# A mixture-of-experts decoder step: w_down dealt eight rows to a partition and loaded a whole expert at a time

## The chip, the cores and the metric

The kernel runs on one core of one Trainium2 chip. The metric is the device time of one execution in microseconds; the time of a kernel is the median of its runs. The profile is of one execution, and its times are counted from the first instruction of the program.

## The reference

One layer of a decoder trunk for 272 prompt positions (16 of them learned meta tokens) and 8 samples, model width 1024, all in float32:

```
h = rms_norm(x) * g_mix
u_pool, c_gate, b_gate, v, gate_logits = split(h @ w_in)          # 1024 -> 4096
x += (sig(g_a) * pooling_mixer(u_pool) + sig(g_b) * conv_mixer(c_gate, b_gate, v)) @ w_o
t = rms_norm(x) * g_ffn
gates, experts = softmax(top_4(t @ w_router + b_router))          # 32 experts
for e in experts:
    hgu  = t[rows of e] @ w_gu[e] + b_gu[e]                       # 1024 -> 2048
    gate = min(hgu[:, :1024], 7);  up = clip(hgu[:, 1024:], -7, 7)
    act  = gate * sigmoid(1.702 * gate) * (up + 1)
    x[rows of e] += row_gate * (act @ w_down[e] + b_down[e])      # 1024 -> 1024
y = rms_norm(x) * g_final
```

Each expert has 8 MB of w_gu and 4 MB of w_down, and each is used once. The prompt's meta rows are dropped from the output; the last rows of the pooling and convolution inputs are returned too.

## The kernel before

**First stage (to about 175 us).** The mixers: w_in is read in 16 blocks through slots of `gu_ring`, split into a high and a low part, and multiplied three ways (line 971); then the branches (1002), w_o (1029 to 1038), the router, and the ranks of the tokens in each expert. Small rows (biases, states, scales) are loaded by the sync queue with `load_rows` (383) and turned by TensorE in `turn_small_rows` (936), between the fourth and the fifth chunk of the input product. `bgu_rows` holds b_gu as 128 rows of 512 and is turned with four transposes (944 to 946); `keep_small_rows` (1371) copies the result into `bias_gu`.

**Experts.** The loops go over the 32 experts. An expert has 64 slots. TensorE does for expert i: `gate_up` (1209: 8 rows k of four products, two halves h of the columns side by side in the array, 512 columns each), between them the scatter of expert i-2 (1188); then `way_back` and `gather` for the next expert, then `down` of expert i-1 (1243: eight rows f of two products), then `turn` of expert i (1260), which turns gate and up into columns, 4 j x 128 columns for each half. VectorE and ScalarE add biases, make the activation `actT` and keep results.

**Which row lies where.** `turn` reads column 4p + j of each half of 512 into partition p. So row f = 4h + j of `actT` holds, in partition p, activation 512h + 4p + j, and the w_down rows are dealt the same way: in each half of 512 rows, four rows in a row to a partition.

**Buffers and loads.** `gu_ring` holds the w_gu of two experts (16 MB), `down_ring` the w_down of one (4 MB). All weights are loaded from the sync queue (SP), in an order written out by hand (lines 380 to 596); a wait in that queue holds all that is behind it. `gu_used` counts rows of `gate_up` that are done (8 an expert), `down_used` pairs of rows of `down` (4 an expert). w_gu comes as two loads of 4 MB an expert (`item_half` and `load_half`, 32 KB for each partition in one run) or as four of 2 MB (`item_gu` and `load_gu`, 16 KB in a run; experts 2 and 3 and the last ones). w_down comes as two loads of 2 MB, each 16 KB for a partition in one run (`item_down`, 481, and `load_down`, 440):

```python
def item_down(i, e):
    for h in range(2):
        sp.wait_ge(down_used, 4 * i + (2 * h - 2))
        load_down(e, h, True)
```

`item_down` serves experts 2 to 29; experts 0 and 1 are loaded in smaller pieces around the first stage (`load_first_rows`, `load_down`), experts 30 and 31 in pieces of 1 MB and 512 KB (`down_rows`, 577). `down` waits for `down_landed[0]` before row 0 and for `down_landed[1]` before row 4.

The order of the loads changes along the way. For experts 2 to 8 both gate-up halves of expert i+2 stand ahead of the down load of i. Then (519 to 532) only the first half of i+2 stands ahead, with the second half of i+1; between the down loads of experts 8 and 9 there is one gate-up half. From line 533 on both halves of i+1 stand ahead of the down load of i, and between the down loads of experts 19 and 20 there is one half again.

Of the kernel before, what the change touches and what calls it, by code (L numbers as in the profile page):

```python
# [14 lines left out]
P = 128  # L15
D = 1024
KT = D // P
HALF = 512
CH = HALF // P
# [6 lines left out]
E, TOPK = 32, 4  # L26
SLOTS = 64
# [26 lines left out]
def build(nc, x_prompt, x_sample, state_pool, state_conv, meta_tokens, g_mix, w_in, w_pool_grp, pool_scale,  # L54
          w_pool_up, w_conv, w_conv_out, w_o, g_ffn, w_router, b_router, w_gu, b_gu, w_down, b_down, g_final,
          y_prompt, y_sample, new_pool_prompt, new_conv_prompt, new_pool_sample, new_conv_sample):
    with ExitStack() as ctx:
# [32 lines left out]
        down_ring = sb("down_ring", [P, KT, D])  # L90
# [9 lines left out]
        ident = sb("ident", [P, P])  # L100
# [4 lines left out]
        XgT = sb("XgT", [P, KT, SLOTS])  # L105
# [22 lines left out]
        PS = ctx.enter_context(nc.psum_tensor("PS", [P, 8, HALF], F32))  # L128
# [19 lines left out]
        low = gu_ring[:, KT:2 * KT, :].rearrange("p k n -> p (k n)")  # L148
# [8 lines left out]
        cbT = low[:, 12992:14048].rearrange("p (k t) -> p k t", t=TOK)  # L157
        mT = low[:, 14336:16384].rearrange("p (k t) -> p k t", t=PROMPT)

        bgu_rows = low[:, 6656:6656 + HALF]  # L160
        pool_rows = low[0:SAMPLE * PBUF, 8704:9216]
        conv_rows = low[0:SAMPLE * CBUF, 9216:9728]
        param_rows = low[0:16, 9728:9856]
# [75 lines left out]
        rows_landed = sem("rows_landed")  # L239
# [76 lines left out]
        down_landed = [sem(f"down_landed{h}") for h in range(2)]  # L316
# [62 lines left out]
        def _(sp):  # L379
# [1 line left out]
                sp.dma_start(Y[:, t, :], x_prompt[0, P * t:P * t + P, :]).then_inc(x_landed[t], 16)  # L381

            def load_rows():
                for c in range(CH):
                    sp.dma_start(bgu_rows[E * c:E * c + E, :], b_gu[0, :, HALF * c:HALF * c + HALF]
                                 ).then_inc(rows_landed, 16)
                sp.dma_start(pool_rows, state_pool[0].rearrange("b r d -> (b r) d")).then_inc(rows_landed, 16)
                sp.dma_start(conv_rows, state_conv[0].rearrange("b r d -> (b r) d")).then_inc(rows_landed, 16)
                sp.dma_start(param_rows[0:4, :], pool_scale[0].rearrange("(k p) -> k p", p=P)).then_inc(rows_landed, 16)
                sp.dma_start(param_rows[4:16, :], w_conv[0].rearrange("w (k p) -> (w k) p", p=P)  # L390
                             ).then_inc(rows_landed, 16)
                sp.dma_start(gffn_rows, g_ffn[0].rearrange("(m c) -> m c", c=HALF)).then_inc(rows_landed, 16)
# [14 lines left out]
                             ).then_inc(wo_landed[h], 16)  # L407

            def load_first_rows(e, rows, js, signal):
                src = w_down[0, e, 0:HALF, :].rearrange("(p j) n -> p j n", j=CH)  # L410
                sp.dma_start(rows, src[:, js, :]).then_inc(signal, 16)

            load_first_rows(0, down_beside[:], slice(0, 2), beside_landed)
# [23 lines left out]
                             ).then_inc(gu_landed[CH * parity + 2 * h], 16)  # L437
                sp.sem_inc(gu_landed[CH * parity + 2 * h + 1], 16)

            def load_down(e, h, dynamic):  # L440
                rows = slice(HALF * h, HALF * h + HALF)
                src = w_down[0, bass.ds(e, 1), rows, :].rearrange("a (p j) n -> (a p) (j n)", j=CH) \
                    if dynamic else w_down[0, e, rows, :].rearrange("(p j) n -> p (j n)", j=CH)
                sp.dma_start(down_ring[:, CH * h:CH * h + CH, :].rearrange("p j n -> p (j n)"), src
                             ).then_inc(down_landed[h], 16)


            load_wo(0)
# [13 lines left out]
                load_row(1, 1, k)  # L462
            sp.wait_ge(wo_high_read[0], 1)
            sp.wait_ge(wo_split, 2)
            load_down(0, 1, False)
            sp.wait_ge(wo_done, 3)
            load_first_rows(0, down_ring[:, 2:4, :], slice(2, 4), down_landed[0])
            load_first_rows(1, down_ring[:, 0:1, :], slice(0, 1), next_landed)
# [10 lines left out]
            load_first_rows(1, down_ring[:, 1:2, :], slice(1, 2), next_landed)  # L479

            def item_down(i, e):
                for h in range(2):
                    sp.wait_ge(down_used, 4 * i + (2 * h - 2))
                    load_down(e, h, True)

            def item_gu(i, e, parity, chunks=range(CH)):
                for m in chunks:
# [15 lines left out]
            sp.wait_ge(down_used, 2)  # L503
            load_first_rows(1, down_ring[:, 2:4, :], slice(2, 4), down_landed[0])
            sp.wait_ge(down_used, 4)
            load_down(1, 1, False)
            item_half(4, 4, 0)
            item_down(2, 2)
            with sp.Fori(0, AHEAD - 1) as pair:
# [65 lines left out]
                load_row(E - 1, 1, k, last_rows[k - CH])  # L575

            def down_rows(e, first, n):
                h, j = divmod(first, CH)
                return w_down[0, e, HALF * h:HALF * h + HALF, :].rearrange("(p j) n -> p j n", j=CH)[:, j:j + n, :]

            for q in range(CH):
                sp.wait_ge(down_used, 4 * before + (q - 3))
# [329 lines left out]
        def _(pe):  # L912
# [21 lines left out]
                warm(WARM[1 + t])  # L934

            def turn_small_rows():
                pe.wait_ge(rows_landed, 144)
                nc.tensor.transpose(PS[:, 4, 8:24], param_rows, ident[0:16, 0:16])
                by_r = gffn_rows.rearrange("m (p r) -> m r p", r=CH)
                for q in range(CH):  # L940
                    last = nc.tensor.transpose(PS[:, 4, 24:32].rearrange("p (m r) -> p r m", r=CH)[:, q, :], by_r[:, q, :],
                                               ident[0:2, 0:2])
                last.then_inc(rows_turned, 1)
                for j in range(CH):
                    last = nc.tensor.transpose(PS[:, 5, P * j:P * j + P],
                                               bgu_rows.rearrange("e (p j) -> e j p", j=CH)[:, j, :], ident[:])
                last.then_inc(rows_turned, 1)
                n = SAMPLE * PBUF
                for c in range(CH):
                    last = nc.tensor.transpose(PS[:, 6, n * c:n * c + n], pool_rows[:, P * c:P * c + P], ident[0:n, 0:n])  # L950
                last.then_inc(rows_turned, 1)
                n = SAMPLE * CBUF
                for c in range(CH):
                    last = nc.tensor.transpose(PS[:, 7, n * c:n * c + n], conv_rows[:, P * c:P * c + P], ident[0:n, 0:n])
                last.then_inc(rows_turned, 1)
# [253 lines left out]
            def gate_up(i, u, landed, two_before, between=None):  # L1209

                by_halves = type(i) is int and i == 0
                pe.wait_ge(*((first_half_ready, 1) if by_halves else (xg_ready, i + 1)))
                for k in range(KT):
                    if by_halves and k == CH:
                        pe.wait_ge(xg_ready, 1)
                    if between and k >= CH:
                        pe.wait_ge(last_rows[k - CH], 16)
                    elif k % 2 == 0:
                        by_row = 16 if k == 0 and u == 0 and two_before is not None else 0
                        pe.wait_ge(gu_landed[CH * u + k // 2], landed + by_row)  # L1220
                    w = gu_ring[:, KT * u + k, :]
                    for b in range(2):
                        for h in range(2):
                            last = mm(PS[SLOTS * h:SLOTS * h + SLOTS, b, :], XgT[:, k, :],  # L1224
                                      w[:, D * b + HALF * h:D * b + HALF * h + HALF],
                                      start=(k == 0), stop=(k == KT - 1))
                    last.then_inc(gu_used, 1)
                    if two_before is not None and k in (2, 4, 6):
                        scatter_item(two_before, k // 2 - 1)
                    if between and k in between:  # L1230
                        way_back(*between[k])
# [114 lines left out]
        def _(v):  # L1346
# [24 lines left out]
            def keep_small_rows():  # L1371
# [5 lines left out]
                                      ).then_inc(rows_kept, 1)  # L1377
                for b in range(2):
                    nc.vector.tensor_copy(bias_gu[:, :, b, :, :].rearrange("p e j h -> p h j e"),
                                          PS[:, 5, :].rearrange("p (j b h e) -> p b h j e", j=CH, b=2, h=2)[:, b, :, :, :]  # L1380
                                          ).then_inc(rows_kept, 1)

            done()
# [456 lines left out]
```

## Time and profile before

| | us |
|---|---|
| median of 3 runs | 1087.83 (1087.73 to 1089.01) |
| the profiled execution | 1088.68 |
| its span, from first to last instruction | 1087.0 |
| TensorE busy | 1054.4 (97%) |
| VectorE busy | 466.1 (43%) |
| ScalarE busy | 174.2 (16%) |
| granted TensorE clock, mean share | 0.997 |
| bytes read from memory | 431.10 MB |

PE is TensorE, PEld its weight loads, DVE VectorE, ACT ScalarE, POOL GpSimd, SP the sync queue. A matmul's end is modelled, and matmuls overlap, so TensorE's busy share is an upper bound of its use. A name such as L1255 is line 1255 of the kernel above. An issue of a load is the moment at which the queue sends it off; the landing is when all of it has arrived.

### The profile page before, as it was taken

Reading aid. Unit: us, or ns where it says so; the run is one execution under the profiler, and the core shown is the slowest. Engines: PE = TensorE matmul, PEld = TensorE weight load, DVE = VectorE, ACT = ScalarE, POOL = GpSimd, SP = SyncE. Lnnn points to the kernel's source line nnn. Section 1 sums busy time; section 2 is a strip of 40 time slices with the busy share of each in tenths; the row PEclk is TensorE's granted clock in tenths of the full one; section 3 lists DMA queues with packets and bytes.
Section 4 is the critical chain, followed back from the end, with each engine's and each line's share of the span. In section 5 each row is a group of like instructions: output and inputs, shape, how many; then the busy total and the mean of one; then the engine's idle time right before and its main releaser. Section 6 shows DMA issues by size and latency. Waiting matters only on the chain.

```text
span 1087.0 us, 17190 instructions
## 1 busy us (share of the span) xinstructions
PE 1054.4 (97%) x7085; PEld 517.7 (48%) x7085; DVE 466.1 (43%) x780; ACT 174.2 (16%) x296; POOL 11.6 (1%) x23
## 2 busy tenths in 40 slices
PE   8999999999999999999999999999999999999996
PEld 7999975444444444344444333333443334433332
DVE  5577665333333333333333333333333333333335
ACT  5445533100000000000000000000000000000012
POOL 1000100000000000000000000000000000000000
PEclk9999999999999999999999999999999999999998
DMA  9872899999999999999999999999999999999995
GB/s 293 289 227 107 317 402 369 429 383 434 429 432 432 429 429 434 429 426 437 430 423 432 432 428 433 437 426 430 430 432 437 429 423 427 432 427 430 426 420 212
DMA packets 46748, 432.64 MB, mean 398 GB/s; under 512 B 3508, under 2 KB 20676, under 8 KB 25849
## 3 DMA queue, kind: packets, MB, share of 16 engines
q1 hardware_dynamic: 45483, 431.04, 95.4%
q10 hardware_dynamic: 1238, 1.22, 0.4%
q8 instruction: 19, 0.31, 0.1%
q14 instruction: 8, 0.07, 0.0%
HBM read 431.10 MB, written 1.39 MB: 398 GB/s over the span
## 4 chain that ended last, share of the span: by engine, by line
PE 65%; DMA 33%; DVE 1%; issue 0%; SPq 0%; ACT 0%; ACTq 0%; DVEq 0%
PE PS L1224 24%; DMA down_ring<-in_w_down_dram 18%; PE PS L1255 16%; DMA gu_ring<-in_w_gu_dram 14%; PE PS L971 9%; PE PS L1141 3%; PE PS L1002 2%; PE PS L1191 2%; PE PS L1193 1%; PE PS L1239 1%; PE PS L1265 1%; PE PS L1237 1%; PE PS L1038 1%; PE PS L1269 1%; PE PS L1029 1%; PE PS L1031 1%
## 5 line engine op out<-in xcount | busy, mean ns | idle before, releaser
L1224 PE MATMUL PS<-gu_ring,XgT 128*64 128x512 f32 x2048 | 469.7, 599 | 7.6 <-DMA gu_ring<-in_w_gu_dram 7.6
L1224 PEld LDWEIGHTS PS<-gu_ring,XgT 128*64 128x64 f32 x2048 | 134.8, 136 | 270.0 <-issue 246.8
L1255 PE MATMUL PS<-down_ring,actT 128*64 128x512 f32 x984 | 219.9, 596 | 9.8 <-DMA down_ring<-in_w_down_dram 9.7
L1716 DVE TENSOR_TENSOR Y<-PS,Y 128x1024 f32<-128x1024 f32 (+1 forms) x96 | 117.0, 1220 | 225.9 <-PE PS L1193 221.8
L1255 PEld LDWEIGHTS PS<-down_ring,actT 128*64 128x64 f32 x984 | 67.3, 137 | 137.3 <-issue 118.8
L1754 DVE SCALAR_TENSOR_TENSOR y_low<-PS,slot_gate,y_high 128x512 fp32r<-128x512 f32 x31 | 23.3, 750 | 227.2 <-ACT y_high L852 227.2
L864 ACT ACTIVATE work<-PS 128x512 f32<-128x512 f32 x31 | 18.5, 597 | 439.6 <-PE PS L1224 439.6
L971 PE MATMUL PS<-h_high,win_high 128*128 128x264 f32 (+2 forms) x256 | 71.2, 287 | 0.0
L971 PE MATMUL PS<-h_low,win_high 128*128 128x264 f32 (+2 forms) x256 | 70.9, 286 | 0.2 <-DVE h_low L1410 0.2
L971 PE MATMUL PS<-h_high,win_low 128*128 128x264 f32 (+2 forms) x256 | 71.0, 286 | 0.0
L852 ACT ACTIVATE y_high<-PS,slot_gate 128x512 fp32r<-128x512 f32 x31 | 21.3, 687 | 277.1 <-PE PS L1255 277.1
L1141 PEld LDWEIGHTS PS<-pick,XP 128*128 128x128 bf16 x1768 | 63.7, 119 | 0.8 <-issue 0.8
L1141 PE MATMUL PS<-pick,XP 128*128 128x64 bf16 x1768 | 64.0, 197 | 0.0
L1191 PEld LDWEIGHTS PS<-y_high,spread 64*128 64x128 f32 x180 | 16.7, 183 | 73.0 <-issue 73.0
L1652 DVE TENSOR_TENSOR XgT<-PS,params 128x512 f32<-128x512 f32 x31 | 21.4, 692 | 66.7 <-PE PS L1141 66.7
L971 PEld LDWEIGHTS PS<-h_high,win_high 128*128 128x128 f32 x256 | 47.5, 189 | 0.4 <-issue 0.2
L971 PEld LDWEIGHTS PS<-h_low,win_high 128*128 128x128 f32 x256 | 47.3, 188 | 0.5 <-DVE h_low L1410 0.4
L1405 DVE TENSOR_TENSOR win_low<-gu_ring,win_high 128x2048 fp32r<-128x2048 f32 x15 | 34.4, 2293 | 30.4 <-ACT win_high L667 30.4
L971 PEld LDWEIGHTS PS<-h_high,win_low 128*128 128x128 f32 x256 | 47.3, 188 | 0.1
L1731 DVE TENSOR_TENSOR work<-PS,bias_gu 128x512 f32<-128x512 f32 x64 | 44.0, 687 | 3.3 <-PE PS L1269 2.7
L1191 PE MATMUL PS<-y_high,spread 64*128 64x512 f32 x180 | 45.1, 498 | 0.0
L1193 PE MATMUL PS<-y_low,spread 64*128 64x512 f32 x180 | 35.5, 391 | 0.0
(244 smaller groups left out, 784.7 us busy)
## 6 DMA issues: line engine op xcount, KB each, us to landing
gu_ring<-in_w_gu_dram SPq DMA_DIRECT2D x44, 4096.0 KB, 28.0
down_ring<-in_w_down_dram SPq DMA_DIRECT2D x58, 2048.0 KB, 20.5
gu_ring<-in_w_gu_dram SPq DMA_DIRECT2D x29, 2048.0 KB, 29.1
gu_ring<-in_w_gu_dram SPq DMA_DIRECT2D x22, 1024.0 KB, 10.7
gu_ring<-in_w_in_dram SPq DMA_DIRECT2D x16, 1024.0 KB, 9.6
down_ring<-in_w_down_dram SPq DMA_DIRECT2D x6, 1024.0 KB, 23.0
gu_ring<-in_w_down_dram SPq DMA_DIRECT2D x3, 1024.0 KB, 27.0
down_ring<-in_w_pool_up_dram SPq DMA_DIRECT2D x1, 2048.0 KB, 11.7
```

Source lines behind the costliest of these rows:

```text
L971: return mm(PS[:, n % 4, 0:COLS - lo], w[:, k, P * (n % 2):P * (n % 2) + P], h[:, k, lo:COLS], start=first, stop=final)
L1002: last = mm(PS[:, 4 + n % 4, 0:TOK], of(w, k, m), x[:, k, :], start=(k == 0 and part == 0), stop=(k == CH - 1 and part == 2))
L1141: last = mm(rows if rows is not None else PS[:, 5, SLOTS * k:SLOTS * k + SLOTS], XP[:, part, HALF * m:HALF * m + HALF].rearrange("t (p r) ...
L1191: mm(PS[:, 6 + h, :], spread[rows, t, :], y_high[rows, :], start=True, stop=False)
L1193: last = mm(PS[:, 6 + h, :], spread[rows, t, :], y_low[rows, :], start=False, stop=True)
L1224: last = mm(PS[SLOTS * h:SLOTS * h + SLOTS, b, :], XgT[:, k, :], w[:, D * b + HALF * h:D * b + HALF * h + HALF], start=(k == 0), stop=(k = ...
L1255: last = mm(PS[SLOTS * h:SLOTS * h + SLOTS, bank, :], acts[:, f % 4, f // 4, :], weights[:, f, HALF * h:HALF * h + HALF], start=(f == 0), ...
L1405: tt(win_low[:, b % WIN_SLOTS, :], gu_ring[:, b % WIN_SLOTS, :], win_high[:, b % 2, :].bitcast(F32), ALU.subtract).then_inc(win_ready, 1)
L1652: tt(XgT[:], PS[:, 5, :].rearrange("p (k s) -> p k s", k=KT), g_ffn_cols.unsqueeze(2).to_broadcast([P, KT, SLOTS]), ALU.mult).then_inc(xg_ ...
L1716: tt(Y[rows, t, :].rearrange("p (h n) -> p h n", h=2), PS[rows, bank:bank + 2, :], Y[rows, t, :].rearrange("p (h n) -> p h n", h=2), ALU.a ...
L1731: tt(hgu[:, HALF * b:HALF * b + HALF].rearrange("p (c s) -> p c s", s=SLOTS), PS[:, 2 + b, :].rearrange("p (c s) -> p c s", s=SLOTS), bias ...
L1754: stt(y_low[:], PS[:, bank, :], gate[:], y_high[:].bitcast(F32), ALU.mult, ALU.subtract).then_inc(low_ready, 1)
```

## The change

Activation row f = 4h + j now holds, in partition p, activation 8p + 4h + j: the w_down rows are dealt eight in a row to a partition over all 1024 rows. To make `turn` produce that, a gate-up product of half h reads the columns 8q + 4h + j (q 0 to 127, j 0 to 3), groups of four in every eight, in place of 512 neighbours, and writes them side by side as before. b_gu is loaded as 64 rows of 1024 and turned with eight transposes. With eight rows to a partition, an expert's w_down is one run of 32 KB for each partition, and `load_all_down` loads it in one transfer; `item_down` waits once, for the end of the product before. The transfer counts on `down_landed[0]`, and the queue itself counts up `down_landed[1]`.

```diff
-        bgu_rows = low[:, 6656:6656 + HALF]
+        bgu_rows = low[0:2 * E, 6656:6656 + D]
...
-                for c in range(CH):
-                    sp.dma_start(bgu_rows[E * c:E * c + E, :], b_gu[0, :, HALF * c:HALF * c + HALF]
-                                 ).then_inc(rows_landed, 16)
+                for b in range(2):
+                    sp.dma_start(bgu_rows[E * b:E * b + E, :], b_gu[0, :, D * b:D * b + D]).then_inc(rows_landed, 16)
...
-                src = w_down[0, e, 0:HALF, :].rearrange("(p j) n -> p j n", j=CH)
+                src = w_down[0, e, :, :].rearrange("(p f) n -> p f n", f=KT)
...
-            def load_down(e, h, dynamic):
-                rows = slice(HALF * h, HALF * h + HALF)
-                src = w_down[0, bass.ds(e, 1), rows, :].rearrange("a (p j) n -> (a p) (j n)", j=CH) \
-                    if dynamic else w_down[0, e, rows, :].rearrange("(p j) n -> p (j n)", j=CH)
-                sp.dma_start(down_ring[:, CH * h:CH * h + CH, :].rearrange("p j n -> p (j n)"), src
+            def load_down(e, h):
+                sp.dma_start(down_ring[:, CH * h:CH * h + CH, :],
+                             w_down[0, e, :, :].rearrange("(p f) n -> p f n", f=KT)[:, CH * h:CH * h + CH, :]
                              ).then_inc(down_landed[h], 16)
+
+            def load_all_down(e):
+                src = w_down[0, bass.ds(e, 1), :, :].rearrange("a (p f) n -> (a p) (f n)", f=KT)
+                sp.dma_start(down_ring[:, :, :].rearrange("p f n -> p (f n)"), src).then_inc(down_landed[0], 16)
+                sp.sem_inc(down_landed[1], 16)
...
             def item_down(i, e):
-                for h in range(2):
-                    sp.wait_ge(down_used, 4 * i + (2 * h - 2))
-                    load_down(e, h, True)
+                sp.wait_ge(down_used, 4 * i)
+                load_all_down(e)
...
             def down_rows(e, first, n):
-                h, j = divmod(first, CH)
-                return w_down[0, e, HALF * h:HALF * h + HALF, :].rearrange("(p j) n -> p j n", j=CH)[:, j:j + n, :]
+                return w_down[0, e, :, :].rearrange("(p f) n -> p f n", f=KT)[:, first:first + n, :]
...
-                pe.wait_ge(rows_landed, 144)
+                pe.wait_ge(rows_landed, 112)
...
-                for j in range(CH):
-                    last = nc.tensor.transpose(PS[:, 5, P * j:P * j + P],
-                                               bgu_rows.rearrange("e (p j) -> e j p", j=CH)[:, j, :], ident[:])
+                for f in range(KT):
+                    last = nc.tensor.transpose(PS[:, 5, 2 * E * f:2 * E * f + 2 * E],
+                                               bgu_rows.rearrange("e (p f) -> e f p", f=KT)[:, f, :],
+                                               ident[0:2 * E, 0:2 * E])
...
-                            last = mm(PS[SLOTS * h:SLOTS * h + SLOTS, b, :], XgT[:, k, :],
-                                      w[:, D * b + HALF * h:D * b + HALF * h + HALF],
+                            last = mm(PS[SLOTS * h:SLOTS * h + SLOTS, b, :].rearrange("s (q j) -> s q j", j=CH), XgT[:, k, :],
+                                      w[:, D * b:D * b + D].rearrange("p (q h j) -> p h q j", h=2, j=CH)[:, h, :, :],
                                       start=(k == 0), stop=(k == KT - 1))
...
-                                          PS[:, 5, :].rearrange("p (j b h e) -> p b h j e", j=CH, b=2, h=2)[:, b, :, :, :]
+                                          PS[:, 5, :].rearrange("p (h j b e) -> p b h j e", j=CH, b=2, h=2)[:, b, :, :, :]
```

## Rows read from the trace of the kernel before

**Rows 1.** The page: TensorE's busy time; DMA share (tenths) and GB/s in 40 slices.
```profile
PE 1054.4 (97%) x7085; PEld 517.7 (48%) x7085; DVE 466.1 (43%) x780; ACT 174.2 (16%) x296; POOL 11.6 (1%) x23
...
DMA  9872899999999999999999999999999999999995
GB/s 293 289 227 107 317 402 369 429 383 434 429 432 432 429 429 434 429 426 437 430 423 432 432 428 433 437 426 430 430 432 437 429 423 427 432 427 430 426 420 212
```
**Rows 2.** The page: the chain that ended last, by engine.
```profile
PE 65%; DMA 33%; DVE 1%; issue 0%; SPq 0%; ACT 0%; ACTq 0%; DVEq 0%
```
**Rows 3.** The same chain in order of time, middle: start us, us, what.
```profile
411.91 25.35 DMA down_ring<-in_w_down_dram
437.30 3.65 PE PS L1255 x16
...
461.37 7.02 PE PS L1255 x32
...
488.81 7.02 PE PS L1255 x32
...
606.74 25.34 DMA down_ring<-in_w_down_dram
632.13 3.68 PE PS L1255 x16
...
661.34 3.68 PE PS L1255 x16
```
**Rows 4.** Timeline of TensorE, late: start us, us, instruction, count, [idle before <-releaser].
```profile
993.04 1.94 PE L1224 MATMUL PS<-gu_ring,XgT 128*64 128x512 f32 x8 [0.43 <-DMA gu_ring<-in_w_gu_dram]
...
1022.40 1.94 PE L1224 MATMUL PS<-gu_ring,XgT 128*64 128x512 f32 x8 [0.42 <-DMA gu_ring<-in_w_gu_dram]
...
1029.72 7.09 PE L1255 MATMUL PS<-down_ring,actT 128*64 128x512 f32 x32
...
1037.90 3.65 PE L1224 MATMUL PS<-gu_ring,XgT 128*64 128x512 f32 x16
1041.98 1.94 PE L1224 MATMUL PS<-gu_ring,XgT 128*64 128x512 f32 x8 [0.42 <-DMA gu_ring<-in_w_gu_dram]
...
1072.97 1.94 PE L1255 MATMUL PS<-gu_ring,work 128*64 128x512 f32 x8
```
**Rows 5.** Weight loads of transposes at L931 (packed), L1056 (every fourth column): ns min/median/max.
```profile
L931 PEld LDWEIGHTS PS<-ident,gu_ring x24: 133/140/230, 8.7 to 12.6; 128*128 128x128 f32 x16, 24*128 24x128 f32 x8
...
L1056 PEld LDWEIGHTS PS<-ident,Y x16: 196/208/218, 159.4 to 168.9; 128*128 128x128 f32 x16
```
**Rows 6.** Timeline of the sync queue: first issue us, us to the last one's end, count.
```profile
228.40 8.83 SPq L436 DMA_DIRECT2D gu_ring<-in_w_gu_dram  x2
...
420.77 0.34 SPq L436 DMA_DIRECT2D gu_ring<-in_w_gu_dram  x1
436.11 5.22 SPq L444 DMA_DIRECT2D down_ring<-in_w_down_dram  x2
...
1004.04 3.76 SPq L444 DMA_DIRECT2D down_ring<-in_w_down_dram  x2
```
**Rows 7.** Line 436 alone, the issue at 420.77: us from issue to landing.
```profile
DMA to landing us min/median/max: 26.2/26.2/26.2
```
**Rows 8.** Transfers from 225 to 231 us in 40 slices of 0.15 us.
```profile
DMA  9995799259900751022002000000099975600000
GB/s 437 437 655 218 328 546 655 109 218 655 437 0 0 328 219 55 0 109 109 0 0 109 0 0 0 0 0 0 0 1092 1311 437 218 218 218 0 0 0 0 0
```
**Rows 9.** Issues at 219.41 (line 444) and 228.40 (line 436) alone: issue to landing.
```profile
DMA to landing us min/median/max: 9.9/9.9/9.9
...
DMA to landing us min/median/max: 13.6/13.6/13.6
```
**Rows 10.** Line 444 alone, the issue at 1007.47: us from issue to landing.
```profile
DMA to landing us min/median/max: 24.7/24.7/24.7
```
**Rows 11.** Timeline of weight loads of the small rows' transposes in the first stage.
```profile
26.54 0.55 PEld L941 LDWEIGHTS PS<-ident,gu_ring 2*128 2x128 f32 x4
27.11 0.56 PEld L945 LDWEIGHTS PS<-ident,gu_ring 128*128 128x128 f32 x4
27.58 0.47 PEld L950 LDWEIGHTS PS<-ident,gu_ring 120*128 120x128 f32 x4
```

More of the change, by code:

```diff
@@ L464, in _ @@
             sp.wait_ge(wo_split, 2)
-            load_down(0, 1, False)
+            load_down(0, 1)
             sp.wait_ge(wo_done, 3)
@@ L505, in _ @@
             sp.wait_ge(down_used, 4)
-            load_down(1, 1, False)
+            load_down(1, 1)
             item_half(4, 4, 0)
```

## The prediction, as it was put down before the changed kernel ran

> **What bounds the kernel now.** I read the page's busy row and slices first. TensorE looks 97% busy, yet the transfers hold about 430 GB/s from slice 8 to slice 38 [rows 1]. Two streams are that close, so the chain must say which one is late. It gives TensorE 65% and transfers 33% [rows 2]. In order of time the chain changes hands: between 461.37 and 488.81 an expert takes 27.44 us and TensorE waits for nothing; between 632.13 and 661.34 an expert takes 29.21 us and the chain is a w_down load, then half a down product [rows 3]. TensorE needs 27.4 us for an expert, the transfers 29.2. One expert is 12 MB (12.58 million bytes), and 12.58 over 29.21 is the 430 GB/s of the slices. So from about 230 us the load stream is the bound, and TensorE has 1.8 us to spare in each expert. The stretches without waits exist because the hand-written load order is shifted by half a gate-up load at two places, which hands TensorE about 9.7 us each time. After 993 the waits are for gate-up loads, until 1041.98; from there TensorE is the chain to the end [rows 4].
>
> **Gate-up columns.** The 64 gate-up products of an expert read the same 512 columns each, but as groups of four columns in every eight. Their pitch is (3.65 - 1.94)/8 = 0.214 us [rows 4], 13.7 us an expert. No row of before streams columns in groups, so I bound it: below nothing; above by the nearest row, weight loads whose columns lie four elements apart, 208 ns against 140 ns packed, 1.5 times [rows 5]. That would be 6.9 us an expert. I take nothing: those loads use one element in four, while here four neighbours are read together, and up to 1.8 of 13.7 us, 13%, the load stream hides anyway. The Trainium skill, page "SBUF — State Buffer", section "Door 1: The DMA port swizzle (why `[64,N]` ≈ `[32,N]`)", has lines of 16 bytes and a penalty for each new line that is not used at least twice. Four neighbouring float32 fill one such line, so by it the price here is nothing, and for one element in four it is not; the weight loads agree with the second half, and no row of before shows the first.
>
> **Longer runs.** 28 experts (2 to 29) load w_down as one 4 MB transfer in runs of 32 KB instead of two of 2 MB in runs of 16 KB. What that is worth stands in the trace for gate-up: in the middle of the run its 8 MB come as two loads in 32 KB runs and an expert takes 29.21 us [rows 3]; late they come as four loads in 16 KB runs and an expert takes 1022.40 - 993.04 = 29.36 [rows 4]. That is 0.15 us for 8 MB, 0.075 for 4 MB, times 28 = 2.1 us off the stream. The two transfers of the first two experts and the pieces of the last two keep their run lengths.
>
> **One wait instead of two.** The sync queue issued the first half of an expert's down load when half of the previous down product was done, the second half at its end. Now all of it waits for the end, 3.6 us later. Behind that wait stand the next gate-up loads; the second half's wait held them to the same moment, so they move only with TensorE. Where the transfers are well behind, late issue costs nothing: loads land 25 us after issue [rows 3]. It is tight where the order shifts. There only one gate-up half lies between two down loads. The first such place: down load of expert 8 landed at 411.91 + 25.35 = 437.26 [rows 3], the gate-up half behind it was issued at 420.77 [rows 6] and landed 26.2 later [rows 7], at 447.0. The new down product starts when all has landed and takes 7.1 us [rows 4], so the next load goes out about 444.4, 2.6 us before the queue ends; in before it went out at 436.11 [rows 6]. How long is a load on its way? One was issued at 228.40 into a queue that was running dry [rows 6]: the old packets thin out between 226.5 and 228.8, new ones start at 229.35, 0.95 us after the issue [rows 8]. So new packets come at 445.4 to 445.9, when most engines have idled for a moment but the last one, which sets the landing, is still busy: in the load before that one the last packets end at 228.8, the landing is 219.41 + 9.9 = 229.3 [rows 8, 9], so packets end some 0.5 us before it, here at 446.5. I take a loss of nothing. The upper end: that load took 13.6 us to land [rows 9], 3.9 more than the 9.7 between 437.26 and 447.0; less the 2.6 of warning that is 1.3 us. The second place (experts 19 and 20) has the same order, so 0 to 2.6 us for both.
>
> **One landing instead of two.** TensorE now starts a down product only when 4 MB are in. In the middle it waits for the end of the load instead of its half and finishes 7.1 instead of 3.65 us after it: it falls 3.4 us behind the transfers, but the cadence stays 29.2. That lag must be paid where TensorE ends the program. The last such product is expert 29's. Its second half was issued at 1004.04 + 3.76 - 0.33 = 1007.47 [rows 6] and landed 24.7 later [rows 10], 1032.2; TensorE had begun at 1029.72 on the first half [rows 4]. Beginning at 1032.2 costs 2.5 us; 0.42 us of waiting before 1041.98 goes away [rows 4], so 2.05 us remain. After that TensorE runs without a wait to the last down rows at 1072.97 [rows 4], so nothing gives it back.
>
> **The first stage.** The gate and up biases are turned by eight transposes of 64 rows in place of four of 128, while TensorE is the chain. Four took 27.58 - 27.11 = 0.47 us; four narrow ones just ahead took 0.57 [rows 11], so the cost goes by the instruction: 0.5 us more (0.4 to 0.7), and it delays every later issue. Two fewer bias loads on the sync queue and the DVE copies of the same elements change nothing that is waited for.
>
> **Sum.** -2.1 + 2.05 + 0.5 + 0 = about +0.45 us. The profiled execution took 1088.68 (span 1087.0 and 1.7 around it), which is 0.85 above the median of the runs, 1087.83; the difference carries over, so 1088.3.
>
> **Rivals.**
> - *The queue runs dry at the two shifts.* For it: only 2.6 us of warning. Against: 0.95 us from issue to first packet. Price 1.3 us each: 1090.9 (slower, 0.28%). It decides from about 0.9 us each on.
> - *Grouped columns stream more slowly.* At 1.5 times: 32 experts x 6.9 = 221 us, less 1.8 us of spare time in some 24 experts, so about 1265. It decides from 13% on. Against it stands that only one-in-four access was seen to cost.
> - *The stream's gain reaches the end.* If an expert 29 load lands early enough that TensorE doesn't wait, and the transposes hide, what remains is -2.1: 1085.7, just under 0.2%. Against it: the landing is 2.5 us after TensorE's arrival.
> - *Each load has a price of its own, and 28 of them fall away.* From 1.8 us a load the stream would need less than TensorE's 27.4 us, TensorE would bind, and 28 x 1.8 = 50 us would go: 1038. Against it: with two loads more in each expert, at half the run length, the cadence differs by 0.15 us [rows 3, 4]. The Trainium skill, page "SBUF — State Buffer", section "The DMA setup-cost knee (why "@ 1 MiB" ≠ asymptote)", gives each transfer a price of about 2 us; in this queue, where the next load is already waiting, the trace doesn't show it.
>
> **How the numbers follow.** Within 0.2% is 2.2 us either way, about what a measurement of this kernel can tell from no change. Forecast 0.62 (its own range 1086.9 to 1089.7); dry queue 0.14; slow columns 0.07; gain reaches the end 0.14, half of it just past the bound; fixed price 0.03. So faster 0.11, same 0.68, slower 0.21. The range 1085.6 to 1091.5 takes in all but the slow columns, the fixed price and the far part of a dry queue (13.6 - 9.7 = 3.9 us at each shift), some 0.2.
>
> **What would show it.** Right: expert cadence in the middle near 29.14; gate-up matmuls at 0.214 us; a wait for the down load before each down product and none inside it; the last gate-up product some 0.5 us later than 1037.90 to 1041.98 stand now; landings 9.7 apart through 447 and 758. Wrong: gate-up pitch above 0.24, a landing gap well over 9.7 after the shifts, or TensorE waiting for loads after 1042.

## The result and the profile after

The kernel after takes 1091.93 us (median of 13 runs, 1089.75 to 1093.31), the kernel before beside it 1088.48 (13 runs). The medians differ by 3.45 us, the means by 3.03; the ratio over all runs is 1.0027, 95% interval 1.0020 to 1.0034: slower by about 2.9 us. Against the median that the forecast was made from that is 1.0027 x 1087.83 = 1090.8 us, inside the range (1085.6 to 1091.5) at its slow end, and not the 1088.3, within 0.2%, that was forecast. The median as it was measured, 1091.93, lies 0.4 us above the range. The profiled execution of after took 1093.31 us (span 1091.5), the longest of its runs, so it shows somewhat more than the median does.

The page of after, which answers to [rows 1, 2]: busy time; DMA share and GB/s in 40 slices; the chain by engine and by line.

```profile
PE 1055.7 (97%) x7088; PEld 521.5 (48%) x7089; DVE 465.8 (43%) x780; ACT 174.3 (16%) x296; POOL 11.6 (1%) x23
...
DMA  9873899999999999999999999999999999999993
GB/s 291 287 227 107 322 397 370 430 390 423 437 429 434 430 434 430 407 436 429 434 431 429 436 428 437 424 440 424 438 426 435 430 427 429 431 430 430 428 419 143
...
PE 65%; DMA 33%; DVE 1%; issue 0%; SPq 0%; ACT 0%; ACTq 0%; DVEq 0%
DMA down_ring<-in_w_down_dram 30%; PE PS L1256 21%; PE PS L1225 20%; PE PS L972 9%; DMA gu_ring<-in_w_gu_dram 3%; PE PS L1142 3%; PE PS L1003 2%; PE PS L1192 2%; PE PS L1266 1%; PE PS L1194 1%; PE PS L1240 1%; PE PS L1039 1%; PE PS L1238 1%
```

The shares by engine are those of before: this page alone would say that nothing happened. What moved is which load the chain runs through, now nearly only `w_down`. The slice from 437 to 464 us has fallen to 407 GB/s; that is the first order shift.

The waits of TensorE by line: what for, us in total, times, longest. First over the whole run of after, then of before.

```profile
PE PS L1256 <- DMA down_ring<-in_w_down_dram: 20.3, 13, 2.8
...
PE PS L1225 <- DMA gu_ring<-in_w_gu_dram: 0.5, 1, 0.5
```

```profile
PE PS L1255 <- DMA down_ring<-in_w_down_dram: 9.7, 13, 1.3
PE PS L1224 <- DMA gu_ring<-in_w_gu_dram: 7.6, 12, 1.6
```

The wait has moved to one place in an expert, as forecast, and its longest instance is the last one. Only 13 of the 28 down products wait, not each of them: behind the two shifts TensorE has no waits for some experts, as in before. The chain of after in the middle, in order of time:

```profile
609.74 21.82 DMA down_ring<-in_w_down_dram
631.60 7.11 PE PS L1256 x32
...
726.29 21.83 DMA down_ring<-in_w_down_dram
748.17 7.09 PE PS L1256 x32
```

From 631.60 to 748.17 are four experts: 29.14 us each, where [rows 3] had 29.21. A product starts when all 4 MB are in and runs whole, 32 matmuls. The end, TensorE's timeline of after, answers to [rows 4]:

```profile
1032.04 9.95 PE L1256 MATMUL PS<-down_ring,actT 128*64 128x512 f32 x32 [2.83 <-DMA down_ring<-in_w_down_dram]
...
1043.08 5.37 PE L1225 MATMUL PS<-gu_ring,XgT 128*64 128x512 f32 x24
...
1049.05 1.94 PE L1225 MATMUL PS<-gu_ring,XgT 128*64 128x512 f32 x8
...
1077.51 1.94 PE L1256 MATMUL PS<-gu_ring,work 128*64 128x512 f32 x8
```

TensorE stood 2.83 us in front of expert 29's down product, and the product itself took 9.95 us where [rows 4] has 7.09. Why is in the stretches around it (us, PE busy and other engines, granted clock, DMA share, GB/s):

```profile
1020.00:1031.00 11.00, 9.21 (x95) 4.73 (x93) 4.25 (x6) 1.15 (x3) 0.00 (x0) 1.00 0.98 420
1031.00:1038.00 7.00, 5.96 (x16) 1.75 (x18) 0.00 (x0) 0.00 (x0) 0.00 (x0) 0.51 0.99 424
```

From 1031 to 1038 TensorE was granted half its clock, the 1.2 GHz level, after the idle time that began at 1029.21. The second stretch in before has 1.00:

```profile
1031.00:1038.00 7.00, 7.00 (x38) 2.87 (x36) 0.33 (x1) 0.69 (x1) 0.00 (x0) 1.00 1.03 438
```

The last down rows start 1077.51 - 1072.97 = 4.54 us later than in [rows 4], and TensorE waits for no load in between.

The landing that it waited for: the issue of expert 29's load at 1008.84 and, ahead of it, the last gate-up loads of expert 30 (two issues, the later one at 984.52), us to landing.

```profile
L446 SPq DMA_DIRECT2D down_ring<-in_w_down_dram x1: 328/328/328, 1008.8 to 1008.8; - x1
...
DMA to landing us min/median/max: 23.2/23.2/23.2
...
L429 SPq DMA_DIRECT2D gu_ring<-in_w_gu_dram x2: 364/364/365, 984.0 to 984.5; - x2
...
DMA to landing us min/median/max: 32.3/34.5/36.7
```

The forerunner landed at 984.52 + 36.73 = 1021.25 and expert 29's load at 1008.84 + 23.16 = 1032.00: 10.75 us for 4 MB, which take 9.71 elsewhere (expert 28's landed at 1001.67, 9.71 after its forerunner). That 1.0 us is the second thing that the forecast doesn't have. Among the transfers between the two landings (1021.3 to 1032.1) is one that is no load, in a queue of its own (packets, MB, share of 16 engines' time):

```profile
q8 instruction: 1, 0.02, 0.6%
```

It is a packet of 16 KB that takes one engine for 1.09 us, from 1026.35 on; what it does to the landing is worked out below.

**The first shift.** Timeline of the sync queue of after, the load of expert 9:

```profile
444.47 0.34 SPq L446 DMA_DIRECT2D down_ring<-in_w_down_dram  x1
445.26 0.34 SPq L435 DMA_DIRECT2D gu_ring<-in_w_gu_dram  x1
```

It landed 12.3 us later, at 456.73, which is 9.73 after the load ahead of it (447.00). The second one likewise: 767.56, 9.73 after 757.83. On the landing itself nothing was lost. But the transfers from 443 to 449 us, in 40 slices, then packets and bytes, show a hole that before doesn't have:

```profile
DMA  5099550500500005998975050000599990005995
...
DMA packets 70, 1.77 MB, mean 295 GB/s; under 512 B 16, under 2 KB 16, under 8 KB 16
```

In before the same 6 us moved 2.44 MB. Most of the 16 transfer engines had run out of work; the slowest, which alone sets the landing, had not. What they lost is their lead over it. Packets between 1019.3 and 1020.9 us, around the end of the load ahead of expert 29's, in after:

```profile
DMA packets 48, 0.79 MB, mean 492 GB/s; under 512 B 16, under 2 KB 16, under 8 KB 16
```

and in before:

```profile
DMA packets 56, 0.72 MB, mean 451 GB/s; under 512 B 12, under 2 KB 12, under 8 KB 12
```

An engine closes its part of a load with a packet under 512 B. By 1020.9 all 16 have done so in after (first 1019.85, last 1020.75: a spread of 0.9 us); in before 12 have, and the last does at 1021.92, 2.5 us after the first. In after the first engine ended 2.7 us before the last at the landing of 272.26, and 0.6 at that of 456.73. The time by which an engine ends its part of a load ahead of the last one is called its lead here, and the time from the first end to the last the spread.

### The profile page after: what moved, and what is told of

Same layout as the page of the kernel before. It is cut to its first block, busy times and chain, and to the rows that moved or that the text cites. A ratio compares the mean times of both kernels' runs of the same rounds, so it can differ in the third digit from the quotient of the medians.

```text
span 1091.5 us, 17147 instructions
## 1 busy us (share of the span) xinstructions
PE 1055.7 (97%) x7088; PEld 521.5 (48%) x7089; DVE 465.8 (43%) x780; ACT 174.3 (16%) x296; POOL 11.6 (1%) x23
## 4 chain that ended last, share of the span: by engine, by line
PE 65%; DMA 33%; DVE 1%; issue 0%; SPq 0%; ACT 0%; ACTq 0%; DVEq 0%
DMA down_ring<-in_w_down_dram 30%; PE PS L1256 21%; PE PS L1225 20%; PE PS L972 9%; DMA gu_ring<-in_w_gu_dram 3%; PE PS L1142 3%; PE PS L1003 2%; PE PS L1192 2%; PE PS L1266 1%; PE PS L1194 1%; PE PS L1240 1%; PE PS L1039 1%; PE PS L1238 1%; PE PS L1030 1%; PE PS L1032 1%; PE PS L1270 1%
## 5 line engine op out<-in xcount | busy, mean ns | idle before, releaser
L1256 PE MATMUL PS<-down_ring,actT 128*64 128x512 f32 x984 | 222.7, 605 | 20.4 <-DMA down_ring<-in_w_down_dram 20.3
```

The source lines that it names most:

```text
L1256: last = mm(PS[SLOTS * h:SLOTS * h + SLOTS, bank, :], acts[:, f % 4, f // 4, :], weights[:, f, HALF * h:HALF * h + HALF], start=(f == 0), ...
```

## The experiments

All ratios are to the kernel before, run beside each kernel, with 95% intervals.

**1. Expert 29's load in two halves again**, the rest as after.

```diff
-            item_down(more * E + (E - 3), E - 3)
+            for h in range(2):
+                sp.wait_ge(down_used, 4 * (more * E + (E - 3)) + (2 * h - 2))
+                load_down(E - 3, h)
```

> The changed kernel, with expert 29 alone loaded in two halves again, each with its own wait and its own landing (experts 2 to 28 stay whole). Theory 'last load' (the loss is made where TensorE waits for the whole load of expert 29 and then computes at a lower granted clock): TensorE starts that down product on its first half as before, the 2.8 us wait ahead of it and the 9.95 us product (7.09 before) go, and the time falls by about 4 us against the changed kernel's profiled execution, to 1087 to 1088.5, 0 to 0.15% faster than before. Rival 'spread out' (the loss comes bit by bit, from columns in groups or from the loads of every expert): 1090.5 to 1092, as the changed kernel. Rival 'first stage' (the eight transposes and the late start of the stream): the same 1090.5 to 1092.

1088.72 us (1087.81 to 1089.70), ratio 0.9999 [0.9990, 1.0008]: the theory's side, 0.2 us above its range. One load of 28 carries the whole loss. TensorE's timeline of this run:

```profile
1030.03 7.09 PE L1258 MATMUL PS<-down_ring,actT 128*64 128x512 f32 x32
...
1043.00 1.94 PE L1227 MATMUL PS<-gu_ring,XgT 128*64 128x512 f32 x8 [1.12 <-DMA gu_ring<-in_w_gu_dram]
```

The product starts on the first half and takes 7.09 us. It still ends level with before, not 2 us ahead: the first half landed 6.28 us after its forerunner in place of 4.9, and the gate-up load behind it comes 1.12 us late. The profiled execution is also the slowest of this kernel's runs, and it lost time at the start: the granted clock (third column from the right) fell there, behind the small transposes.

```profile
25.00:37.00 12.00, 12.00 (x85) 11.58 (x84) 2.29 (x1) 2.92 (x4) 0.00 (x0) 0.86 0.87 276
```

In after and before the same stretch has 1.00; the w_in load behind it goes out at 36.60 here and at 35.11 in after.

**2. TensorE kept busy during the last wait**: twelve products of the identity with itself ahead of expert 29's down product, into a bank that is free there. Their output is read by nobody.

```diff
+                for _ in range(filled):
+                    mm(PS[:, 2, 0:P], ident[:], ident[:], start=True, stop=True)
...
+            item(before, 0, landed, two_before, from_end(4), filled=12)
```

> The changed kernel, with twelve products of the identity (128 columns each, into a bank that is free then) between the gather and the down product of expert 29, while the load is on its way; they are read by nobody. It parts the wait from the clock. Theory 'last load, with the clock': the load still lands at about 1032, but TensorE isn't idle ahead of it, the granted clock stays at full and the product takes 7.1 instead of 9.95 us: 1089 to 1090. Rival 'last load, wait alone' (the lower clock is incidental to the time): 1091 to 1093, no gain. If the fillers overrun the landing they cost up to 0.3 us.

1090.76 us (1089.52 to 1093.25), ratio 1.0022 [1.0013, 1.0031]: between the theory's 1089 to 1090 and the rival's 1091 to 1093.

```profile
1029.77 2.92 PE L1248 MATMUL PS<-ident 128*128 128x128 f32 x24
1033.24 7.09 PE L1258 MATMUL PS<-down_ring,actT 128*64 128x512 f32 x32 [0.54 <-DMA down_ring<-in_w_down_dram]
...
1041.41 5.37 PE L1225 MATMUL PS<-gu_ring,XgT 128*64 128x512 f32 x24
```

The twelve products are 24 records. With no idle time of more than 0.54 us the product takes 7.09 us again, and this profile has the full clock (1.00) up to 1083. This fits the account that the 9.95 came from the wait, by way of the clock. It is worth 2.86 us in the profiled execution of after, and 1.2 us between the medians (0.5 by the ratios, whose intervals overlap, so the times alone don't show it). The wait itself is left: the load landed 11.24 us after its forerunner here.

**3. The new dealing with all down loads in halves**: columns in groups, eight transposes, but `item_down` as in before.

```diff
             def item_down(i, e):
-                sp.wait_ge(down_used, 4 * i)
-                load_all_down(e)
+                for h in range(2):
+                    sp.wait_ge(down_used, 4 * i + (2 * h - 2))
+                    load_half_down(e, h)
```

> The changed kernel's deal of rows and its grouped columns, but every expert's down load in two halves of 2 MB with two waits and two landings, as before (runs of 16 KB). Theory: grouped columns cost nothing and the stream runs as before, so only the first stage's four more transposes remain, 0.3 to 0.5 us: 1088.7 to 1089.2. Rival 'columns in groups cost': gate-up pitch above 0.214 us and a time at or above the changed kernel's 1091 to 1092.

1089.11 us (1088.60 to 1089.86), ratio 1.0006 [0.9997, 1.0015], as the theory has it. What is left of the change without its loads costs some 0.6 us, the size of the four more transposes; the interval does not exclude nothing.

**4. The old dealing with the whole expert in one transfer**, two runs of 16 KB in each partition, one wait.

```diff
-                for h in range(2):
-                    sp.wait_ge(down_used, 4 * i + (2 * h - 2))
-                    load_down(e, h, True)
+                sp.wait_ge(down_used, 4 * i)
+                src = w_down[0, bass.ds(e, 1), :, :].rearrange("a (h p j) n -> (a p) h (j n)", h=2, j=CH)
+                sp.dma_start(down_ring[:].rearrange("p (h j) n -> p h (j n)", h=2), src).then_inc(down_landed[0], 16)
+                sp.sem_inc(down_landed[1], 16)
```

> The kernel before, with one load of 4 MB and one wait for each of experts 2 to 29, in two runs of 16 KB for each partition: one landing without longer runs. Theory: landings of 4 MB come 9.79 us apart, not 9.71, the stream gains nothing, and the whole price at expert 29 remains: 1.5 to 2 us above the changed kernel, 1092.5 to 1094.5. Rival 'what counts is one transfer, not the length of the runs': landings 9.71 apart and the time of the changed kernel, 1090.5 to 1092.

1094.26 us (1093.56 to 1094.96), ratio 1.0053 [1.0039, 1.0067]. Its 4 MB land 9.79 us apart, as two loads of 2 MB do; after's land 9.71 apart. So the gain comes from the longer runs, not from the fewer transfers. The 0.075 us (9.787 less 9.714 in the mean, from 290 to 870 us) for each of 28 loads is 2.1; the kernel is 2.3 us slower than after (2.8 by the ratios), though it is spared the transposes. In its profile another 1.4 us were lost at the second shift, where the load landed at 769.83, 11.21 us after the one ahead of it. Here too a wait at the end is followed by a slow product (TensorE's timeline):

```profile
1033.55 8.78 PE L1256 MATMUL PS<-down_ring,actT 128*64 128x512 f32 x32 [1.88 <-DMA down_ring<-in_w_down_dram]
```

**5. Halves at the two shifts and at the end** (experts 9, 20 and 29); `item_down_halves` is the `item_down` of before.

```diff
-            item_down(i, i)
+            item_down_halves(i, i)
...
-            item_down(more * E + (E - 3), E - 3)
+            item_down_halves(more * E + (E - 3), E - 3)
```

> The changed kernel with three experts' down loads in halves again (two waits, two landings): 9 and 20, before which the transfer queue runs nearly dry, and 29. The other 25 stay whole. Theory 'lead eaten': at the two shifts most transfer engines idle for a moment; the one that sets the landings loses nothing there, but the others lose the lead with which they later hid the 16 KB fetch of program text at about 1026, so that the load of expert 29 landed 10.75 us after its forerunner in place of 9.7 (in the run with expert 29 in halves, 6.28 in place of 4.9). With the lead kept, that gap is 4.9 a half and the gain of the longer runs, about 1.7 us, reaches the end: 1087.0 to 1087.8. Rival 'fetches hit whatever the lead': the gap stays 1 to 1.4 us too long and the time is that of the kernel with only expert 29 in halves, 1088.4 to 1089.

1087.49 us (1086.84 to 1091.37), ratio 0.9994 [0.9985, 1.0002]. A second set of runs later:

> The run with experts 9, 20 and 29 in halves once more, to tell it from the kernel before: 1087.5 as the first time, ratio 0.9985 to 0.9999. If the first time was chance: 1088.5, ratio 1.000. In its profile, if the lead of the faster transfer engines is what hides the program text, the loads of expert 29 land within 0.3 us of 9.8 after their forerunner.

1087.63 us (1086.92 to 1089.79), ratio 0.9997 [0.9988, 1.0006]. The medians are 1.15 and 0.7 us under before, the ratios 0.65 and 0.3 us; neither interval excludes no change. The expected landing within 0.3 us of 9.8 missed: expert 29's halves took 10.34 us, and 10.03 the first time.

**6. Halves at the two shifts only** (9 and 20); expert 29 whole.

> The changed kernel with the down loads of experts 9 and 20 in halves, expert 29 whole. It parts the two losses. Theory 'lead eaten, and last load': the load of expert 29 lands 9.7 us after its forerunner, 1 us earlier than in the changed kernel, but TensorE still waits for it, in most executions at the lower clock afterwards: 1090 to 1091.5, some 1 us under the changed kernel. Rival 'fetches hit whatever the lead': 1091.5 to 1092.5, no gain.

1090.19 us (1089.39 to 1096.37), ratio 1.0017 [1.0005, 1.0028], 1.7 us under after (1.1 by the ratios, whose intervals overlap). The load of expert 20, the last that the edit touches, lands 240 us ahead of the issue of expert 29's, and yet expert 29's load lands 9.77 us after its forerunner, not 10.75. TensorE's timeline:

```profile
1031.37 8.78 PE L1261 MATMUL PS<-down_ring,actT 128*64 128x512 f32 x32 [1.85 <-DMA down_ring<-in_w_down_dram]
```

The wait has shrunk from 2.83 to 1.85 us, and the slow product from 9.95 to 8.78.

**7. The eight transposes done four times**, on top of run 3.

```diff
-                for f in range(KT):
+                for f in 4 * tuple(range(KT)):
```

> The new deal with every down load in halves (1089.1 measured), and the eight transposes of the bias rows made four times over, with the same result. Theory: TensorE's first stage sets the start of the load stream, so 24 more transposes at 0.12 us, 2.9 us, reach the end whole: 1091.7 to 1092.3. Rival 'hidden': the stream has room in the first stage and the time stays within 0.6 us of 1089.1.

1094.47 us (1093.29 to 1094.73), ratio 1.0048 [1.0035, 1.0061]: 5.4 us over run 3 (4.6 by the ratios), above both expectations and more than the time of the transposes. Weight loads of the transposes in after, then in this run:

```profile
26.95 0.96 PEld L945 LDWEIGHTS PS<-ident,gu_ring 64*128 64x128 f32 x8
```

```profile
27.10 3.61 PEld L946 LDWEIGHTS PS<-ident,gu_ring 64*128 64x128 f32 x32
```

Four times the work is 2.65 us more. With it goes the clock: from 25 to 37 us it was 0.72 (third column from the right), where run 3 has 1.00:

```profile
25.00:37.00 12.00, 12.00 (x81) 11.37 (x80) 3.94 (x2) 2.20 (x2) 0.00 (x0) 0.72 0.93 296
```

The w_in load after it is issued 4.9 us later than in run 3 (40.37, against 35.47), and the profiled execution ends 5.6 us later (span 1093.0 against 1087.4): a delay of the first stage goes to the end undiminished.

**8. Every fourth column**: the old dealing in memory, with the gate-up products reading columns j, j+4, ... and writing them in the order that the turn wants.

```diff
-                            last = mm(PS[SLOTS * h:SLOTS * h + SLOTS, b, :], XgT[:, k, :],
-                                      w[:, D * b + HALF * h:D * b + HALF * h + HALF],
+                            last = mm(PS[SLOTS * h:SLOTS * h + SLOTS, b, :].rearrange("s (j q) -> s j q", j=CH), XgT[:, k, :],
+                                      w[:, D * b + HALF * h:D * b + HALF * h + HALF].rearrange("p (q j) -> p j q", j=CH),
```

> The kernel before with its own deal and loads, but the gate-up products read every fourth column (one float32 of each 16 bytes) in place of neighbours, and the transposes of gate and up then read neighbours in place of every fourth: the same result. It prices access one step worse than groups of four. If the 1.5 times of the strided weight loads held for streamed columns, gate-up would go from 0.214 to 0.32 us a product and the time to about 1265. Rival 'the stream has room in it': pitch 0.214 and 1088 to 1089, or a little under, by the shorter weight loads of the transposes.

1542.51 us (1542.26 to 1543.22), ratio 1.4168 [1.4148, 1.4189], far above the 1265 that was expected.

```profile
1031.84 7.40 PE L1224 MATMUL PS<-gu_ring,XgT 128*64 128x512 f32 x16
...
1039.84 3.80 PE L1224 MATMUL PS<-gu_ring,XgT 128*64 128x512 f32 x8
```

The pitch is (7.40 - 3.80)/8 = 0.45 us in place of 0.214, more than the 1.5 that the weight loads of [rows 5] pay.

**9. Halves at the shifts and from expert 25 on**, with `item_down_halves` as in run 5.

> The kernel after, with the down weights of experts 9, 20 and 25 to 29 in halves, each half issued as in the kernel before; the others whole. Theory (what a whole load costs is only its late start at the end of the program and the lead that the transfer engines lose at the two shifts): TensorE stands 1.78 us ahead of the down product of expert 28 in the run with only 9, 20 and 29 in halves; in halves this wait goes, but the gate-up loads behind it then hold it (row 7's pair landed at 1020.27 where TensorE came to row 6 at about 1021.0), so only some 0.7 us of the 1.8 can be gained, less 4 x 0.075 = 0.3 us of longer stream: 1087.1, 0.4 us under the run with three experts in halves, and 1.4 under the kernel before; it is hardly to be told from the former. Rival (the halves at the end cost the stream as much as they give TensorE): 1087.5 to 1088.0.

1088.00 us (1086.84 to 1089.46), ratio 0.9998 [0.9989, 1.0007]: no gain over run 5; the rival's figure. Its profile holds an accident that tells more than its time. A slow product at 748.36 (8.78 us, after a wait of 1.66) made TensorE late, and the load of expert 21, whole, went out at 784.76 into a queue that was nearly empty. The transfers from 784 to 788 us:

```profile
DMA  7999000007000000799999909000900000079999
...
DMA packets 53, 1.21 MB, mean 303 GB/s; under 512 B 16, under 2 KB 16, under 8 KB 16
```

The engines' spread fell there from 2.1 to 0.8 us (landings of 787.24 and 797.14), and at the end the second half of expert 29 landed 6.24 us after the first in place of 4.89.

## Why the forecast missed

The time fell into the stated range, but not by the forecast's sum: +0.45 us was forecast and some +2.9 measured. What the prediction named for the middle came true (29.14 us for an expert, 0.214 us a product, landings 9.73 apart at both shifts). The miss lies behind expert 29's load: the gate-up product behind it was to move by some 0.5 us and moved by 5.2 (1043.08, before 1037.90). That the time is that of the rival of the dry queue (1090.9) is chance: the shifts had a part in the loss, but after did not pay the rival's 1.3 us at either of them.

**Columns: right.** Gate-up takes 1.94, 3.65 and 5.37 us for 8, 16 and 24 products in after, the 0.214 us of before. The Trainium skill, page "SBUF — State Buffer", section "Door 1: The DMA port swizzle (why `[64,N]` ≈ `[32,N]`)", says that a line of 16 bytes must be used at least twice and that changing lines costs. The runs agree on both sides: four neighbours of 4 bytes are free, one in four costs 0.24 us a product (run 8).

**Longer runs: right in size, and then spent.** -2.1 was forecast. The stream of after starts 0.9 us later (the landing of 229.3 [rows 9] is 230.2), and expert 28's load lands 1.1 us earlier (1001.67, before 1002.79): 2.0 us gained in between. But expert 29's landed only 0.15 us earlier (1032.00, before 1032.15).

**One wait instead of two: the step that failed.** "I take a loss of nothing" held at the place itself: issue at 444.47 (forecast 444.4), next landing 9.73 later; the rival's 1.3 us did not show there. What the step overlooked is that a load lands with its slowest engine while 15 others may be ahead. Idling them cost no landing then, and left a later disturbance nothing to be hidden by. The disturbance near the end is the 16 KB packet of the instruction queue (at 1026.35 in after, 1029.25 in before). Spread of the 16 engines' ends on the load ahead of expert 29's, and how much later than usual expert 29's load, or its halves together, landed:

| run | spread, us | lost, us |
|---|---|---|
| before | 2.5 | 0.0 |
| 3, all halves | 2.2 | 0.0 |
| 4, old dealing, whole | 1.8 | 0.0 |
| 6, halves at the shifts | 2.4 | 0.05 |
| 5, and again | 2.1, 2.2 | 0.25, 0.55 |
| after | 0.9 | 1.0 |
| 9, lead lost at 785 | 0.85 | 1.35 |
| 2, kept busy | 0.8 | 1.5 |
| 1, last in halves | 0.6 | 1.25 |

The semaphore of a load counts the ends of all 16 engines, and they show what happens. In each of the ten profiles 15 engines keep their places to each other within 0.02 us while one falls back, by 1.47 us in before and 1.53 to 1.58 in the others. The landing is late by what that engine's lead doesn't cover. Its lead was 1.77 us in before, 1.70 in run 3, 1.73 in run 4 and 1.49 in run 6 (lost 0 to 0.05); 1.30 and 0.98 in run 5 and its repeat; 0.52 in after, 0.32 in run 1, 0.19 in run 9 and none in run 2 (lost 1.04 to 1.53). So what counts is the lead of the engine that is struck, and the spread only says how large it can be. The packet itself takes 1.09 us; where the other 0.4 to 0.5 come from is open, and the packet could not be taken out.

Run 6 changed the shifts alone and brought the landing back, so the shifts are shown to be what took the lead; each kernel has one profile. A hole can also cost its landing at once: in run 4 the second shift's load came 1.4 us late (769.83), with one engine set back behind the others. The lead that these then had (a spread of 1.8 us in place of 0.6) is why run 4 lost nothing at the end. So the rival's price was paid once, in run 4, and in after not at all.

**One landing instead of two: right place, too small.** +2.05 was forecast, from a wait of 2.5 us less 0.42. The wait was 2.83. What was missing is the price of waiting itself: the half clock, 2.86 us in this profile. The Trainium skill, page "TensorE: Matmul & The Clock Gate", section "HAM oscillation — how this bites in real kernels", describes matmuls that run slowly after each wait for a transfer, with waits of 3 to 5 us. The trace agrees for the one wait of 2.83 us (0.51 of the clock, 9.95 us for 7.09); of the shorter waits only some were followed by it (last section). The forecast had no term for it. Run 1 measures the whole term: after is 3.2 us over it (3.0 by the ratios), where +2.05 was forecast. In the middle such slow products cost nothing by themselves, since TensorE has time to spare there, though one of them took the lead away in run 9; behind the last wait nothing gives them back.

**First stage: right.** 0.96 against 0.47 us [rows 11], as forecast 0.5 more; run 3 shows 0.6 in the time. What the term lacks is that the clock can fall behind these transposes, as in the profile of run 1, where the next w_in load went out 1.5 us later than in after.

**The sum.** By the profile: 0.3 us later at the start of the experts, the stream's gain eaten but for 0.15 us, so 2.3 us later at expert 29's product (1032.04, before 1029.72), 2.86 for the clock, 0.42 and some smaller waits saved: 4.54. By the medians, where the profile of after is the worst of its runs, the miss of 2.4 us (+2.9, forecast +0.45) lies within what the shifts (1.1 by the ratios of after and run 6, 1.7 by their medians) and the clock (0.5 to 1.2) come to, 1.6 to 2.9 together; the runs don't part it more finely. Two prices of the change were in no term: a lead, and a clock.

## What to carry to other kernels

A load that is whole only at its end moves the wait of its consumer to one longer stretch. That is free while the stream is the bound, and is paid after the last one: keep the last load in pieces, however the others are merged. A queue that nearly runs dry may cost nothing at its own landing and take away the lead of the engines that were ahead; look at the ends of all 16 of them, not at the landing alone. Where a wait on TensorE's path is counted, give the product behind it at half the clock a price and a chance of its own.

## What the runs showed of the hardware

- A short wait can be enough for the half clock, but mostly isn't. In eleven profiles (all but run 8's) after 225 us, 76 of TensorE's waits lasted 1.6 to 1.9 us; behind 10 of them the clock fell and a product of 7.09 us took 8.78 (1.88 us ahead of it in run 4, 1.85 in run 6, 1.66 in run 9), behind the others, such as that of 1.78 at 1000.74 in run 5, it didn't. Behind the 32 waits of 1.0 to 1.6 us it never fell, and behind the one of 2.83 it did. Small transposes, with TensorE shown busy throughout, can bring it too (0.72 from 25 to 37 us in run 7, 0.86 in run 1).
- The 16 transfer engines of one queue drift 2 to 3 us apart and then keep their places. In the load that holds a 16 KB instruction packet one of them falls back by about 1.5 us, and the load lands later only by the part that this engine's lead doesn't cover (0 to 1.5 us in ten profiles).
- Fewer, larger transfers are worth nothing here by themselves (9.79 us for 4 MB in one load or in two); runs of 32 KB in place of 16 KB are worth 0.075 us for 4 MB (9.71).
- One in four float32 columns, streamed, costs 2.1 times the packed product; four neighbours in every eight cost nothing.
